# First MLP weight unit split in two halves, and two gate quarters loaded ahead of it

**Trace summary.** The page is one execution under the profiler, slowest core; times in us unless marked ns, Lnnn a source line. Parts: engine busy times, 40 slices in busy tenths (PEclk is TensorE's granted clock), DMA queues, the critical chain, the costliest instruction groups (busy, mean ns, idle before and its releaser), DMA issues.

```text
span 974.6 us, 11463 instructions
## 1 busy us (share of the span) xinstructions
PE 957.4 (98%) x4791; PEld 789.4 (81%) x4791; DVE 532.4 (55%) x598; ACT 334.1 (34%) x437; POOL 35.7 (4%) x70
## 2 busy tenths in 40 slices
PE   8889999999999999999999999999999999999997
PEld 6658888888888888889888888988888888888886
DVE  6686464553465446686766546755455324433444
ACT  6554422331243134264222323542143114313422
POOL 3002000010001001000101000000000000000000
PEclk9899999999999999999999999999999999999999
DMA  9997273345334444314656431254423332233201
GB/s 306 304 352 260 85 256 130 130 170 182 130 130 167 173 141 156 125 62 177 200 173 238 156 108 44 89 194 164 158 87 108 103 114 87 87 98 119 87 22 65
DMA packets 80587, 144.66 MB, mean 148 GB/s; under 512 B 3950, under 2 KB 33746, under 8 KB 80536
## 3 DMA queue, kind: packets, MB, share of 16 engines
q1 hardware_dynamic: 78376, 139.52, 42.2%
q0 software_dynamic: 2160, 4.41, 1.3%
HBM read 141.79 MB, written 2.13 MB: 148 GB/s over the span
## 4 chain that ended last, share of the span: by engine, by line
PE 94%; DMA 2%; DVE 2%; issue 1%; ACT 1%; POOL 0%; DVEq 0%; SPq 0%; POOLq 0%
PE ps L416 30%; PE ps L418 30%; PE ps L417 29%; DMA win<-in_ada_w_dram 1%; PE ps L612 1%; DMA raw<-in_ada_w_dram 1%; PE ps L619 1%; PE ps L527 1%; PE ps L647 0%; DVE w_parts L1081 0%; PE ps L690 0%; PE ps L445 0%; PE ps L638 0%; DVE y L1151 0%; PE ps L632 0%
## 5 line engine op out<-in xcount | busy, mean ns | idle before, releaser
L1081 DVE TENSOR_TENSOR w_parts<-raw,w_parts 128x2048 fp32r<-128x2048 f32 x81 | 185.6, 2292 | 258.4 <-ACT w_parts L837 258.4
L416 PE MATMUL ps<-in_hi,w_parts 128*128 128x512 f32 (+1 forms) x784 | 290.0, 370 | 0.9 <-DVE in_lo L1162 0.5
L417 PE MATMUL ps<-in_lo,w_parts 128*128 128x512 f32 (+1 forms) x784 | 288.0, 367 | 0.0
L418 PE MATMUL ps<-in_hi,w_parts 128*128 128x512 f32 (+1 forms) x784 | 288.0, 367 | 0.0
L837 ACT ACTIVATE w_parts<-raw 128x2048 fp32r<-128x2048 f32 x81 | 154.7, 1911 | 387.8 <-PE ps L418 386.8
L416 PE MATMUL ps<-w_parts,mid_hi 128*128 128x512 f32 x576 | 224.4, 390 | 0.0
L418 PE MATMUL ps<-w_parts,mid_lo 128*128 128x512 f32 x576 | 224.1, 389 | 0.0
L417 PE MATMUL ps<-w_parts,mid_hi 128*128 128x512 f32 x576 | 224.1, 389 | 0.0
L416 PEld LDWEIGHTS ps<-in_hi,w_parts 128*128 128x128 f32 x784 | 147.7, 188 | 29.2 <-issue 3.3
L418 PEld LDWEIGHTS ps<-in_hi,w_parts 128*128 128x128 f32 x784 | 147.8, 188 | 24.6
L417 PEld LDWEIGHTS ps<-in_lo,w_parts 128*128 128x128 f32 x784 | 147.8, 189 | 24.1
(11 more groups left out here) (152 smaller groups left out, 469.2 us busy)
## 6 DMA issues: line engine op xcount, KB each, us to landing
raw<-in_ffn_w_dram SPq DMA_DIRECT2D x64, 1024.0 KB, 5.1
ada_raw<-in_ada_w_dram SPq DMA_DIRECT2D x56, 512.0 KB, 5.5
raw<-in_conv_in_w_dram SPq DMA_DIRECT2D x16, 512.0 KB, 4.9
raw<-in_ada_w_dram SPq DMA_DIRECT2D x4, 1024.0 KB, 11.0
ada_sum<-in_ada_w_dram SPq DMA_DIRECT2D x4, 1024.0 KB, 12.9
win<-in_ada_w_dram SPq DMA_DIRECT2D x4, 1024.0 KB, 11.9
raw<-in_conv_in_w_dram SPq DMA_DIRECT2D x4, 1024.0 KB, 5.5
raw<-in_conv_out_w_dram SPq DMA_DIRECT2D x4, 1024.0 KB, 5.4
```

The source lines that it names most:

```text
L416: nc.tensor.matmul(o, hi, b_hi, start=start, stop=False)
L417: nc.tensor.matmul(o, hi, b_lo, start=False, stop=False)
L418: return nc.tensor.matmul(o, lo, b_hi, start=False, stop=stop)
L1081: nc.vector.tensor_tensor(w_lo[:, u % W_SLOTS, :], raw[:, u % RAW_SLOTS, :], w_hi[:, u % W_SLOTS, :].bitcast(F32), ALU.subtract).then_inc( ...
```

**Starting point.**

| what | value |
|---|---|
| median of three runs | 974.17 us |
| the profiled execution: its own time, and its span | 976.7 us, 974.6 us |
| TensorE busy, share of the span | 957.4 us, 98% |
| VectorE, ScalarE busy | 532.4 us, 334.1 us |
| chain that ended last, TensorE's share | 94% |
| SyncE's wait ahead of `load(1)` for `add_up` of piece 7 | 7.9 us, ending at 44.05 us |
| issue of pieces 10 and 11 | 44.48 us, 45.07 us |
| issue of pieces 12 and 13 | from 49.70 us, behind `d_lo` |
| `add_up` of pieces 13 and 14 starts on TensorE | 62.73 us, 67.79 us |
| first product of the MLP starts | 70.31 us |

**Reference program.**

```python
sh_m, sc_m, gt_m, sh_f, sc_f, gt_f = split(silu(c) @ ada_w[i] + ada_b[i], 6)
h = modulate(rms_norm(x, norm_g[i, 0]), sh_m, sc_m)
y = pool_mixer(h, ...) if i == 0 else short_conv_mixer(h, ...)
x = x + gt_m * rms_norm(y, norm_g[i, 1])
hf = modulate(rms_norm(x, norm_g[i, 2]), sh_f, sc_f)
x = x + gt_f * rms_norm(square(relu(hf @ ffn_w1[i])) @ ffn_w2[i], norm_g[i, 3])
```

**Patch.** SyncE issues pieces 10 and 11 (the last two gate quarters) ahead of `load(1)` and no longer behind it. The split of unit 1 is made in two halves on ScalarE and on VectorE; on VectorE the second half stands behind the fourth tile of the new x, and on ScalarE behind the squares of the third pool group. TensorE waits for the first half alone ahead of the parts that use only it (`pair == 0`). The sum of piece 14 stands ahead of `turn_up(8)` and no longer between two turns of x.

```diff
@@ SyncE
-            for i in range(2, 10):
+            for i in range(2, PRE_F):
                 load_pre(i)
             load(1)
-            for i in range(10, PRE_F + 6):
+            for i in range(PRE_F, PRE_F + 6):
                 load_pre(i)
@@ TensorE
                     pe.wait_ge(f_lo, FIRST_MADE.index((side, pair)) + 1)
-                    need_weights(1)
+                    if pair == 0:
+                        pe.wait_ge(first_half_lo, 1)
+                    else:
+                        need_weights(1)
...
                 turn_first(0, 0)
-                add_up(PRE_F + 2)
                 turn_first(0, 2)
...
             stay_busy(0, 6)
+            add_up(PRE_F + 2)
             turn_up(8)
@@ ScalarE
+            def first_unit_hi(h):
+                act.wait_ge(raw_in[1], raw_value(1))
+                cols = slice(h * 2 * UN, (h + 1) * 2 * UN)
+                nc.scalar.activation(w_hi[:, 1, cols], raw[:, 1, cols], ACT.Copy).then_inc(w_hi_ready if h else first_half_hi, 1)
...
             group_squares(1)
-            split_hi(1)
+            first_unit_hi(0)
             group_squares(2)
+            first_unit_hi(1)
             group_squares(3)
@@ VectorE
+            def first_unit_lo(h):
+                if h:
+                    dve.wait_ge(w_hi_ready, 2)
+                else:
+                    dve.wait_ge(first_half_hi, 1)
+                cols = slice(h * 2 * UN, (h + 1) * 2 * UN)
+                nc.vector.tensor_tensor(w_lo[:, 1, cols], raw[:, 1, cols], w_hi[:, 1, cols].bitcast(F32), ALU.subtract).then_inc(w_lo_ready if h else first_half_lo, 1)
...
             group_gate(0)
-            split_lo(1)
+            first_unit_lo(0)
             group_out(3)
...
             first_x(3)
+            first_unit_lo(1)
             first_norm(2)
             first_norm(3)
```

More of the change, by code:

```diff
@@ L176, in trunk @@
         gate_in, a_in, sh_in = sem("gate_in"), sem("a_in"), sem("sh_in")
+        first_half_hi, first_half_lo = sem("first_half_hi"), sem("first_half_lo")
         w_hi_ready, w_lo_ready, unit_done, bank_done = sem("w_hi_ready"), sem("w_lo_ready"), sem("unit_done"), sem("bank_done")
```

**Forecast.** It took the time until the first MLP product, where the loads and VectorE's chain meet, as the bound: 1.04 + 0.4 - 0.2, about 1.2 us earlier, so 974.2 - 1.2 = 973.0 us, range 970.8 to 974.9.

**After the run.** Run time stayed within half a per cent, up by 0.34%.

The changed kernel took 977.05 us (median of 7 runs, 976.45 to 977.80) against 973.96 us (7 runs, 972.28 to 974.63) for the kernel before: ratio 1.0034, 95% interval 1.0025 to 1.0044. It is slower by about 3.3 us, taken from the ratio; the two medians lie 3.1 us apart.

What follows compares the result with a forecast made beforehand.

Steps and rivals of the forecast that it cites:

- the loads come 3 us earlier: Before the first MLP product: with pieces 10 and 11 issued earlier, what follows lands about 3 us earlier, off the path.
- VectorE's wait of 1.04 us: VectorE's wait at 67.33 us for TensorE's turn, ahead of the first MLP product; it goes, a gain of 1.04 us.
- half a split: On VectorE ahead of the new x: half of the 2.28 us split is saved, 0.4 us of the 1.1 us counted.
- the wait for the first unit: ScalarE and VectorE waiting in order for the load landing at about 52 us; only in the slower case, not summed.
- strongest rival: First unit's load lands at about 52 us, engines wait, TensorE's clock falls: 2 to 4 us lost, near 976 us; slower 0.07.
- The rival's other part: TensorE, idle more often between 59 and 69 us, falls to the lower clock during the first part; slower 0.07.
- the base from which the times were taken: Profile positions used before the first MLP product: operation after the split at 54.61 us, product at 70.38 us.
- the hole in the loads: DMA engines nearly idle from 43 to 46 us (60 GB/s); filling it brings later loads about 3 us earlier.
- I count nothing more: Sum of piece 14 (1.0 us) leaves the turns, but there mostly covered the wait for the first input; no gain counted.
- the second half of the split: On VectorE ahead of the fourth tile: 1.1 us where VectorE waited 0.7 us for ScalarE; 0.2 us charged.

**Why the prediction was wrong.**

It said 973.0 us, 1.2 us faster, by: the loads come 3 us earlier and leave the path, VectorE's wait of 1.04 us goes, half a split saves another 0.4 us. The measured time was 977.05 us, 0.34% slower.

**The main cause** is that the first unit's load was put behind two more pieces of 1 MB, while two engines that work in order still have its split in front of the work on the new x. In the changed kernel the load was issued at 41.34 us and landed at 53.19 us; ScalarE stood 6.01 us for it and VectorE, which needs ScalarE's half, 5.09 us. Issued ahead of these two pieces, the same load landed after 5.2 to 6.2 us instead of 11.8 us. At the 348 GB/s of these stretches one piece takes 3.0 us, so two pieces are about the difference.

With the order of the loads alone put back the kernel took 975.14 us (ratio 1.0013 against 1.0034); with the order alone changed in the kernel before it took 979.64 us (ratio 1.0063); with only the split in halves in the kernel before it took 974.06 us, and with the changed order on top of that 976.82 us on the same chip (ratios 1.0014 and 1.0041); and with the changed order kept and the split moved behind that work it took 974.99 us (ratio 1.0014), though the load still landed at 52.9 us. The wait in order is the cost, not the later landing as such. It accounts for about 2.0 us of the 3.3 us (1.0034 against 1.0013 and 1.0014; the pair on the same chip gives 2.8 us). The rest, about 1.3 us, is still there in the kernels that have the halves and no long wait, and no trace shows its cause.

The Trainium skill, "DMA: Bandwidth & Descriptors", section "Queues, rings and completion order", says that on each DMA engine descriptors are taken in ring order, though a later one may finish its write before an earlier one. The 11.8 us from issue to landing behind two more pieces, against 5.2 to 6.2 us ahead of them, agree with the order.

**Step that failed: the wait for the first unit was left out of the sum.** The sum has no term for the moment at which the load lands against the moment at which ScalarE and VectorE ask for it. The prediction named the case as its strongest rival, that the load would land at about 52 us with both engines waiting in order, a loss of 2 to 4 us ending near 976 us, and gave it a chance of 0.07. That is what happened: it landed at 53.2 us and VectorE waited 5.09 us. The rival's other part, a lower clock during the first part of the MLP, did not happen: the changed kernel's clock was 0.85 in 55 to 60 us and 0.80 in 60 to 65 us, behind TensorE's idle time in 50 to 60 us (busy 3.10 and 1.61 us of 5), but whole from 65 us on, and the kernel before too has 0.78 in 60 to 65 us.

**Step that failed: the base from which the times were taken.** The prediction took the engines' positions from one profiled execution (VectorE's split at 52.41 us) whose own time, 976.7 us, stood in the table beside timed runs of 972.28 to 974.63 us. In it TensorE ran at clock 0.61 (in part at 1.2 GHz) between 40 and 43 us. A second profile of the same kernel, at 974.58 us, has 0.98 there, the split at 50.53 us and the first product at 68.19 instead of 70.31 us, about 2 us earlier. In the changed kernel the operation behind the first half started at 55.42 us. Against the slow execution, where it stood at 54.61 us, that is 0.8 us late, and the change looks free: first products at 70.51 and 70.31 us. From where VectorE stands in the changed kernel itself (47.97 us plus the 1.22 us of the operation) it is a wait of 5 us. That the slow base is why the rival got so small a chance is likely, but no run can show it.

**Step that failed: the hole in the loads, 3 us.** It was read as part of the kernel (60 GB/s from 43 to 46 us). In the second profile these 3 us ran at 271 GB/s. With the changed order and no wait in the way, the sum of piece 13 started 0.9 us earlier (59.81 against 60.68 us).

**Not settled: "I count nothing more" for the early sum of piece 14.** Where the loads end last, that sum of 1.07 us stands ahead of a turn that VectorE waits for: with the order of the loads put back the first product was at 69.12 us, 0.9 us later than in the second profile of the kernel before. But the timed runs do not bear it out: with the order put back the ratio was 1.0013 with the early sum, and 1.0014 with that sum back in its old place as well. In the change as made it costs nothing, since there VectorE is the late one: with the sum alone put back the kernel took 976.82 us (ratio 1.0041 against 1.0034).

**What held:** pieces 12 and 13 did leave the path, and VectorE's wait of 1.04 us for the turn went (none is left in the changed kernel), but only because VectorE came to it late from a longer wait. Half a split less ahead of the pool group was worth 0.5 us where the load came in time, with the halves alone: from the start of the split to the next operation it took 1.73 us against 2.20 us, the 0.4 us that were counted. From the first MLP product on the kernel only shifts (904.3 us in every profile), and the second half of the split, 1.2 us ahead of the norms of tiles 3 and 4, was hidden behind TensorE's first part.

**What stays open.** Three kernels with the halves and without the long wait lie 0.13 to 0.14% above the kernel before: with the order of the loads put back (1.0013), with the split moved back (1.0014), and with the halves alone (974.06 us against 972.88 us, ratio 1.0014, 1.0005 to 1.0023). The trace of the last shows a first product at 66.97 us and no new wait. TensorE's clock over the whole span does not explain it either, as far as so few runs tell: at 0.999 to 1.000 the spans were 971.6 and 971.7 us with the halves alone and 970.1 to 971.2 us for the kernel before on the same chip, and at 0.993 to 0.996 they were 970.5 to 973.6 us and 970.7 to 971.9 us. But with the order of the loads put back, which has the halves too, two runs at 0.999 have 970.7 and 971.3 us against 970.9 to 971.5 us for the kernel before on that chip. So it is not shown what these 1.3 us are, nor that the halves are their cause.

**What to carry to other kernels.**

Before reading a duration or an arrival from a profile, set the profiled execution's own time beside the timed runs; if it lies outside them, look for what is special in it (here the granted clock by stretch), and don't take gaps behind that place as gifts. When a load is put further back in its queue, work out how much later it lands (3.0 us for each 1 MB piece put ahead of it here) and compare with when the first in-order engine asks for it, for each engine. Splitting its use in halves does not shorten the wait if the first half still waits for the whole load; it only shortens the work behind it (about 2 us here: ratio 1.0041 with the late order and halves, 1.0063 with the late order and the whole split).

**What was not expected of the hardware.**

The stretch at the low clock behind TensorE's wait for piece 6 (which ends between 34.7 and 36.1 us) comes in some executions and not in others: clock 0.55 and then 0.61 in the first profile of the kernel before (35 to 40 and 40 to 43 us), 0.67 and 0.98 in the second. Over the eight profiles of this study four have it (0.55 to 0.68 in 35 to 40 us) and four have 1.00 there, among them the changed kernel and that with the halves alone, where nothing ahead of 46 us differs in the code of TensorE. The wait itself does not tell them apart: it was 0.83 and 0.71 us in the two profiles of the kernel before, with the low stretch, and 0.83 and 0.78 us in the changed kernel and the one with the halves alone, without it. First products at 70.31, 68.19 and 66.97 us (kernel before twice, halves alone) go with it. The timed runs of the kernel before show such a spread too: in the experiments their spans go from 970.1 to 973.0 us, which puts the first product at 65.8 to 68.7 us (an estimate, by the 904.3 us behind it), about the size of the effect under study.

The Trainium skill, "TensorE: Matmul & The Clock Gate", section "Part 1: The HAM clock gate (the "warmup" mystery)", says that how many matmuls run at the low clock at the start of a kernel differs between runs of the same kernel. The two profiles of the kernel before agree in kind, in the middle of the start-up and not at its beginning: 0.61 and 0.98 in 40 to 43 us.
